# Expert results normed in slot order and written by an indirect DMA, in a two-layer decoder step

**Trace summary.** The page is one execution under the profiler, slowest core; times in us unless marked ns, Lnnn a source line. Parts: engine busy times, 40 slices in busy tenths (PEclk is TensorE's granted clock), DMA queues, the critical chain, the costliest instruction groups (busy, mean ns, idle before and its releaser), DMA issues.

```text
span 1403.0 us, 19745 instructions
## 1 busy us (share of the span) xinstructions
PE 1350.0 (96%) x7689; PEld 1121.5 (80%) x7689; DVE 1024.0 (73%) x1102; ACT 756.5 (54%) x775; POOL 134.4 (10%) x209
## 2 busy tenths in 40 slices
PE   7999999999898999999999999999899999999996
PEld 5888997789676888888887799779777788888884
DVE  3546857782568989898987356783658889898986
ACT  3435633433425876767676353332444777676765
POOL 5000236200000000000000014200000000000000
PEclk9999999999999999999999999999999999999998
DMA  9664464435964999999994455435984799999981
GB/s 321 205 235 151 150 195 116 126 128 229 368 251 158 346 354 348 347 347 355 340 369 129 150 176 188 132 118 170 374 322 165 255 367 343 349 341 343 358 323 38
DMA packets 102002, 353.67 MB, mean 252 GB/s; under 512 B 6368, under 2 KB 32496, under 8 KB 72224
## 3 DMA queue, kind: packets, MB, share of 16 engines
q1 hardware_dynamic: 97056, 336.09, 66.2%
q0 software_dynamic: 4864, 16.45, 3.4%
HBM read 332.85 MB, written 19.67 MB: 251 GB/s over the span
## 4 chain that ended last, share of the span: by engine, by line
PE 80%; DVE 10%; ACT 4%; DMA 4%; issue 1%; SPq 0%; POOL 0%; DVEq 0%; ACTq 0%; POOLq 0%
PE ps L1882 65%; DMA att_kt<-in_cache_mem_v 2%; DMA raw<-in_xattn_w_kv 1%; PE ps L2252 1%; PE ps L2462 1%; PE ps L2275 1%; DVE mix_s L1593 1%; PE ps L1891 1%; PE ps L2263 1%; DVE x L1313 1%; PE ps L1890 1%; DVE x L1310 1%; PE ps L1992 1%; DVE x L1276 1%; DVE stats L1289 1%
## 5 line engine op out<-in xcount | busy, mean ns | idle before, releaser
L1246 DVE TENSOR_TENSOR w_lo<-raw,w_hi 128x2048 fp32r<-128x2048 f32 x64 | 146.1, 2293 | 135.7 <-ACT w_hi L826 135.5
L1882 PE MATMUL ps<-w_hi,xt_hi 128*128 128x512 f32 x576 | 230.0, 399 | 6.0 <-DVE w_lo L1250 2.3
L1882 PE MATMUL ps<-w_hi,xt_lo 128*128 128x512 f32 x576 | 226.0, 392 | 0.0
L826 ACT ACTIVATE w_hi<-raw 128x2048 fp32r<-128x2048 f32 x64 | 121.8, 1912 | 151.0 <-PE ps L1882 91.5
L1882 PE MATMUL ps<-w_lo,xt_hi 128*128 128x512 f32 x512 | 200.9, 392 | 0.0
L1250 DVE TENSOR_TENSOR moe_lo<-moe_in_raw,w_hi 128x2048 fp32r<-128x2048 f32 x72 | 164.2, 2290 | 22.6 <-ACT w_hi L833 22.6
L1250 DVE TENSOR_TENSOR w_lo<-raw,w_hi 128x2048 fp32r<-128x2048 f32 x72 | 164.8, 2292 | 16.6 <-ACT w_hi L833 16.1
L833 ACT ACTIVATE w_hi<-moe_in_raw 128x2048 fp32r<-128x2048 f32 x72 | 138.1, 1918 | 56.4 <-PE ps L1882 56.4
L833 ACT ACTIVATE w_hi<-raw 128x2048 fp32r<-128x2048 f32 x72 | 137.5, 1912 | 14.8 <-PE ps L1882 14.8
L1882 PE MATMUL ps<-xt_hi,w_hi 128*128 128x320 f32 x448 | 138.6, 309 | 0.2
L1882 PE MATMUL ps<-xt_hi,w_lo 128*128 128x320 f32 x448 | 138.4, 309 | 0.0
(11 more groups left out here) (407 smaller groups left out, 2573.1 us busy)
## 6 DMA issues: line engine op xcount, KB each, us to landing
raw<-in_moe_w_gate SPq DMA_DIRECT2D x48, 1024.0 KB, 5.0
moe_in_raw<-in_moe_w_down SPq DMA_DIRECT2D x48, 1024.0 KB, 4.9
moe_in_raw<-in_moe_w_up SPq DMA_DIRECT2D x32, 1024.0 KB, 5.1
raw<-in_moe_w_up SPq DMA_DIRECT2D x32, 1024.0 KB, 5.6
raw<-in_hgrn_w_in SPq DMA_DIRECT2D x16, 1024.0 KB, 5.5
raw<-in_cache_mem_k SPq DMA_DIRECT2D x16, 1024.0 KB, 6.3
moe_in_raw<-in_moe_w_gate SPq DMA_DIRECT2D x16, 1024.0 KB, 5.2
raw<-in_moe_w_down SPq DMA_DIRECT2D x16, 1024.0 KB, 4.9
```

The source lines that it names most:

```text
L826: nc.scalar.activation(hi_at(hi_slot(k)), raw_at(r), ACT.Copy).then_inc(w_high, 1)
L1246: nc.vector.tensor_tensor(lo_at(slot_of(k)), raw_at(slot_of(k)), hi_at(hi_slot(k)).bitcast(F32), ALU.subtract).then_inc(w_low, 1)
L1882: ins = mm(out, lhs, rhs, start=start and n == 0, stop=stop and n == 2, skip_group_check=shared)
```

**Timings so far.**

| what | value |
|---|---|
| time, median of 3 runs | 1405.01 us (1404.9 to 1406.42) |
| the profiled execution: its time, its span | 1404.8 us, 1403.0 us |
| PE busy | 1350.0 us, 96% of the span |
| DVE busy | 1024.0 us, 73% |
| ACT busy | 756.5 us, 54% |
| chain that ended last | PE 80%, DVE 10%, ACT 4%, DMA 4% |
| DMA | 353.67 MB, mean 252 GB/s |

**Task.**

```python
DN_ALPHA = (2 * DEPTH) ** 0.25

def grouped_moe(x, router_w, router_bias, w_gate, w_up, w_down):
    ...
    for e in range(N_EXPERTS):
        h = jax.nn.silu(x @ w_gate[e]) * (x @ w_up[e])
        y = y + combine[..., e:e + 1] * (h @ w_down[e]).astype(F32)
    return y.astype(x.dtype)

def post_norm(x, h, g, b):
    z = (DN_ALPHA * x + h).astype(F32)
    mu = jnp.mean(z, axis=-1, keepdims=True)
    var = jnp.mean(jnp.square(z - mu), axis=-1, keepdims=True)
    z = (z - mu) * lax.rsqrt(var + LN_EPS)
    return (z * g.astype(F32) + b.astype(F32)).astype(x.dtype)

# in each layer l, last of three steps; the second layer's mixer then reads x
m = grouped_moe(x, router_w, router_bias, moe_w_gate[l], moe_w_up[l], moe_w_down[l])
x = post_norm(x, m, ln_g[l, 2], ln_b[l, 2])
```

**Change tried.** Results no longer go to token order on TensorE. `own_rows_scaled` makes `xa`, the gathered rows of the visit times ALPHA. When the visit is over, `row_sum` adds its PSUM banks to `xa`, and the sum is normed in slot order by ScalarE and VectorE during the next visit. GpSimd then writes the 128 rows to a DRAM table `x_next` by an indirect DMA with the visit's row numbers. The `side` uses "s" and "pt" are gone, and with them `y_hi`, `y_lo`, `pick_t`, the scaling of `x`, `tile_sums` and `tile_scale`; "own" gives visit 0 its own row numbers. Layer 1 loads `x` back from `x_next[0]`, behind four chunks of weights on the sync queue; the turns of `x` wait for that load, behind three memory chunks instead of two. The outputs `y_prompt` and `y_sample` are copied from `x_next[1]`, DRAM to DRAM. And the store of the prompt memory now comes after the loads of the first 12 weight chunks.

```diff
-SIDE = {1: ("s", 0), 3: ("s", 1), 5: ("s", 2), 7: ("s", 3), 9: ("s", 4), 11: ("s", 5),
-        12: ("pt", 0), 14: ("ix", 0), 20: ("t", 0), 21: ("t", 1)}
+SIDE = {5: ("own", 0), 14: ("ix", 0), 20: ("t", 0), 21: ("t", 1)}
+PICK_AFTER = 12
...
+            groups = None
+            dense(3, 2 * KV_BLOCKS[0], None)
             sp.wait_ge(xt_l, 8)
             for part in range(2):
                 sp.dma_start(mem_rows_kept[part], st_kv[("mem_hi", "mem_lo")[part]][:].bitcast(F32)).then_inc(mem_in[part], 16)
-            groups = None
-            done = 3
+            done = 2 * KV_BLOCKS[0]
...
+                if l == 1:
+                    dense(done, done + NR, groups)
+                    sp.wait_ge(mo[0]["out"], groups * 16)
+                    for t in range(TILES):
+                        sp.dma_start(x[0:live(t), t, :], x_next[0][1 + t * P:1 + t * P + live(t), :]).then_inc(x_in, 16)
+                    done += NR
...
-            for t in range(TILES):
-                sp.wait_ge(ln_done, TILES * (3 * LAYERS - 1) + t + 1)
-                rows = a["y_prompt"][0, t * P:(t + 1) * P, :] if t < 2 else a["y_sample"].rearrange("b t c -> (b t) c")
-                sp.dma_start(rows, x[0:live(t), t, :]).then_inc(y_out, 16)
-            sp.wait_ge(y_out, 16 * TILES)
+            sp.wait_ge(mo[1]["out"], nl * 16 + 16)
+            sp.dma_start(a["y_prompt"][0], x_next[1][1:1 + PROMPT, :]).then_inc(y_out, 16)
+            sp.dma_start(a["y_sample"].rearrange("b t c -> (b t) c"), x_next[1][1 + PROMPT:1 + NT, :]).then_inc(y_out, 16)
+            sp.wait_ge(y_out, 32)
...
+                def scatter(i):
+
+                    pool.wait_ge(s["z"], i * 3 + 2)
+                    nc.gpsimd.sem_inc(x_go, 1)
+                    nc.gpsimd.indirect_dma_start(x_next[l][:, :], bass.IndirectOffsetOnAxis(ap=row_out[:, 0:1], axis=0),
+                                                 x[:, 1, :], None).then_inc(s["out"], 16)
                 gather(0)
...
                 with pool.Fori(1, nl) as i:
+                    scatter(i)
                     gather(i)
+                scatter(nl)
+                scatter(nl + 1)
...
+                def row_sums(i):
+
+                    act.wait_ge(s["z"], i * 3)
+                    nc.scalar.activation(m["aside"][:], x[:, 0, :], ACT.Copy, scale=-1.0 / D, accum_out=mean_var[:, 0, 0:1]).then_inc(s["zs"], 1)
+                    act.wait_ge(s["zs"], i * 4)
+                    nc.scalar.activation(m["aside"][:], x[:, 0, :], ACT.Square, bias=mean_var[:, 0, 0:1], accum_out=mean_var[:, 0, 1:2]).then_inc(s["zs"], 1)
+
+                def row_rstd(i):
+
+                    act.wait_ge(s["zs"], i * 4 + 1)
+                    nc.scalar.activation(rstd[:, 0:1], mean_var[:, 0, 1:2], ACT.Ln, bias=ln_eps[:, 0:1], scale=1.0 / D).then_inc(s["zs"], 1)
+                    act.wait_ge(s["zs"], i * 4 + 2)
+                    nc.scalar.activation(rstd[:, 0:1], rstd[:, 0:1], ACT.Exp, scale=-0.5).then_inc(s["zs"], 1)
+
+                def own_rows_scaled():
+
+                    nc.scalar.activation(m["xa"][:], m["xg"][:], ACT.Copy, scale=ALPHA).then_inc(s["xa"], 1)
...
+                def row_sum(i, g):
+
+                    dve.wait_ge(w_used, at(base, g, GCH))
+                    dve.wait_ge(s["xa"], i)
+                    V_.tensor_tensor(x[:, 0, :].rearrange("p (a c) -> p a c", a=2), ps[:, 4:6, :],
+                                     m["xa"][:].rearrange("p (a c) -> p a c", a=2), ALU.add).then_inc(s["z"], 1)
+
+                def row_gain(i):
+
+                    dve.wait_ge(s["zs"], i * 4)
+                    V_.scalar_tensor_tensor(out=x[:, 1, :], in0=x[:, 0, :], scalar=mean_var[:, 0, 0:1], in1=ln_gb[:, 0, :],
+                                            op0=ALU.add, op1=ALU.mult).then_inc(s["z"], 1)
+
+                def row_norm(i):
+
+                    dve.wait_ge(s["zs"], i * 4 + 3)
+                    dve.wait_ge(s["z"], i * 3 + 1)
+                    V_.scalar_tensor_tensor(out=x[:, 1, :], in0=x[:, 1, :], scalar=rstd[:, 0:1], in1=ln_gb[:, 1, :],
+                                            op0=ALU.mult, op1=ALU.add).then_inc(s["z"], 1)
...
                     memory_chunk(db, groups, 0, 0, 4)
-                    for n in range(4):
-                        side(last + 1, "s", n, last * SIDES + 13 + n, (7, 6, 2, 3)[n])
                     memory_chunk(db, groups, 1, 0, 4)
-                    for n in range(4, 6):
-                        side(last + 1, "s", n, last * SIDES + 13 + n, (7, 6)[n - 4])
+                    pe.wait_ge(evac[1], (db + 1) // 2)
+                    pe.wait_ge(s["z"], last * 3 + 3)
+                    memory_chunk(db + 1, groups, 0, 0, 4)
+                    pe.wait_ge(x_in, 80)
                     turn_next(0)
-                    pe.wait_ge(evac[1], (db + 1) // 2)
-                    memory_chunk(db + 1, groups, 0, 0, 4)
-                    pe.wait_ge(s["read"], last * SIDES + 18)
                     turn_next(1)
                     memory_chunk(db + 1, groups, 1, 0, 2)
```

More of the change, by code:

```diff
@@ L168 @@
 X_AFTER = (1, 2, 3, 4)
-SKIPPED = 6
-SIDES = 11
+SIDES = 4
 KT_SLOTS = 5
 def side_start(i):
-    return SKIPPED + 4 if isinstance(i, int) and i == 0 else i * SIDES + 4
+    return 4 if isinstance(i, int) and i == 0 else i * SIDES + 5
 def key_copies(l, n, s):
@@ L192, in side_order @@
     for j, (what, n) in sorted(SIDE.items()):
-        if (what == "s" and first) or (what in ("ix", "t") and last):
+        if (what == "own" and not first) or (what in ("ix", "t") and last):
             continue
@@ L202, in x_rows, with norms @@
     return range(X_AFTER.index(db) * n, X_AFTER.index(db) * n + n) if db in X_AFTER else ()
+def norms(q):
+    return TILES * (q - q // 3)
 def ln_loaded(q):
@@ L292, in decoder_step @@
         row_ix = sb("row_ix", [P, 1], I32)
+        row_out = sb("row_out", [P, 1], I32)
+        x_next = [nc.dram_tensor(f"x_next_{l}", (1 + NT, D), F32, kind="Internal").ap() for l in range(LAYERS)]
         x_rows_out = [nc.dram_tensor(f"x_rows_{l}", (1 + NT, D), F32, kind="Internal").ap() for l in range(LAYERS)]
@@ L342, in decoder_step @@
             "rt": ([EXPERTS, TILES * P], F32),
-            "y_hi": ([P, D], F32R), "y_lo": ([P, D], F32R),
-            "pick": ([P, TILES, P], F32R), "pick_t": ([P, TILES * P], F32R), "cw": ([P, EPG], F32),
+            "xa": ([P, D], F32), "aside": ([P, D], F32),
+            "pick": ([P, TILES, P], F32R), "cw": ([P, EPG], F32),
             "sil": ([P, F], F32), "h": ([P, 2, F], F32),
@@ L393, in decoder_step @@
         mo = [{k: sem(f"mo{l}_{k}") for k in (
-            "xh", "xl", "side", "read", "p", "step", "xgh", "sil", "h", "t", "hth", "htl", "yh", "yl", "scaled", "xg_in")}
+            "xh", "xl", "side", "read", "p", "xgh", "sil", "h", "t", "hth", "htl", "xa", "z", "zs", "out", "xg_in")}
             for l in range(LAYERS)]
@@ L674, in load_ln @@
             def load_ln(q):
-                if q:
-                    pool.wait_ge(ln_done, TILES * q)
+                if q == 3:
+                    pool.wait_ge(mo[0]["z"], nl * 3 + 5)
+                    nc.gpsimd.sem_inc(x_go, 1)
+                elif q:
+                    pool.wait_ge(ln_done, norms(q))
                 pool.dma_start(ln_gb[:, 0, :], a["ln_g"][q // 3, q % 3].partition_broadcast(P)).then_inc(ln_in, 16)
@@ L798, in gather @@
                 def gather(i):
-                    pool.wait_ge(s["read"], side_start(i) + (3 if isinstance(i, int) else 9))
+                    pool.wait_ge(s["read"], side_start(i) + (3 if isinstance(i, int) else 2))
+                    pool.wait_ge(s["xa"], i + 1)
                     nc.gpsimd.sem_inc(x_go, 1)
@@ L857, in tile_rstd @@
             def tile_rstd(q, t):
-                act.wait_ge(ln_var, TILES * q + t + 1)
+                act.wait_ge(ln_var, norms(q) + t + 1)
                 rs = rstd[0:live(t), t:t + 1]
                 nc.scalar.activation(rs, rs, ACT.Ln).then_inc(act_step, 1)
[L861 to L875, removed]
+                act.wait_ge(act_step, norms(q) + t + 1)
                 nc.scalar.activation(rs, rs, ACT.Exp, scale=-0.5).then_inc(ln_rstd, 1)
@@ L1156, in side @@
                 def side(i, what, n, k, bank_no=7):
-                    if what in ("s", "ix"):
+                    if what in ("own", "ix"):
                         return
@@ L1177, in visit @@
                     if not first:
-                        sums_out(g)
+                        row_sums(i)
+                        own_rows_scaled()
                     uses = side_order(first, last_one)
@@ L1192, in visit @@
                                 side(i, what, n, side_start(i) + k + 1)
[L1193 to L1196, removed]
+                        if first and j == 2:
+                            own_rows_scaled()
                         if j + MH < GCH or not last_one:
@@ L1200, in visit @@
                             split_next(j + MH - GCH, g)
```

(98 more changed lines are left out.)

21 lines of the change are left out of this document (5 added, 16 removed).

**Estimate beforehand.** The prediction took TensorE to set the pace in the visits. Its terms, 14 us (visits) + 8 (start) - 3 (between the layers) - 1 (end), made 18 us less: 1387 us, with a range of 1375 to 1399.

**After the run.** The kernel now needs 1.4% more time.

The kernel after took 1424.32 us (median of four runs, 1422.2 to 1428.56) against 1405.26 us: 1.0139 times the time before, with a 95% interval of 1.0117 to 1.0161. It became slower by 19 us. The profiled execution took 1425.76 us, with a span of 1424.0 us.

A forecast was written before the change was run, and what follows sets the result against it.

The forecast's parts named there:

- the one on the visits: In the visits: TensorE sets the pace, so products that leave it save time; 14 us of 19 us counted.
- The products that go: In the visits: scatter products, 17 us over six visits, and pick matrix turns, 0.33 us in each of eight; 19 us.
- The 5 us that the prediction took off for the rate of the weights: In the visits: weights must come faster, estimated 374 GB/s against 361 GB/s, so 14 us of the 19 count.
- a slower clock at the start: At the start: after about 4.6 us of standstill TensorE runs 5 us at clock 0.52; later stores remove both, 8 us.
- its strongest way to a slower kernel: DMA can't exceed about 350 GB/s: each scatter adds 1.7 us to six visits; 1422 us; chance of slower 0.08.
- its 10 us of stall at the reload: Between the layers, in the 1422 us case: the reload of x stalls TensorE by 10 us.
- its tail 5 us longer: At the end, in the 1422 us case: the tail after the last product grows by 5 us.
- The start: At the start: with the stores later, TensorE's standstill behind a queued weight load and its slow clock go; 8 us saved.
- Between the layers: Between layers: 12 products leave, x returns some 20 us after the last product, memory chunks cover 17; 3 us lost, net.
- The end: After the last product: norming one tile, scatter and copy take about 19 us against 18 us; 1 us lost.

**Why the prediction was wrong.**

The forecast was 1387 us (1375 to 1399), 18 us less; measured were 1424.3 us, 19 us more.

**The main cause of the outcome.** The change puts the norming of a visit's rows at the head of the next visit, in the in-order queues of ScalarE and VectorE, ahead of the weight splits that TensorE needs next. In 13.2 us ScalarE does one split where TensorE wants one each 2.8 us, and VectorE's part of each split waits for ScalarE's; TensorE stands for 4.7 us in each of six visits, and then runs a few microseconds at a granted clock of 0.50. With exactly the same work, writes and table loads, but the norming placed behind the first splits, the kernel took 1390.65 us instead of 1424.3 us. That one move is worth 34 us, more than the whole loss against the kernel before. How much of it comes from the later place, how much from cutting the norming into three pieces, and how much from each of the two engines was not tested.

**The step that failed** is the one on the visits: that TensorE sets the pace there, and that "what leaves it there is time saved", 14 us. The products that go were sized rightly, up to rounding (17 us and 2.6 us are 19.6 us, not 19). With the norming moved and its table loads replaced by a straight-line formula, the visits took 19.6 us less than before the change. The 5 us that the prediction took off for the rate of the weights weren't needed. But the step asked only what TensorE loses, and not whether its two suppliers could keep up with the new order of their work. VectorE had little room in the kernel before (busy for 35.6 us of 40 us in the visits), ScalarE more (28.7 us), and at most four split chunks are kept ahead. Totals of busy time don't show the trouble: VectorE had less to do after the change, 998.6 us instead of 1024.0 us. What counted was how few splits were made in one stretch, one in 13.2 us.

In the visits this adds up, by each visit that follows another one: 74.0 us before, less 3.1 us of products and turns, plus 4.7 us of standstill, plus 2.7 us for 12 matmuls that take 5.5 us instead of 2.8 us at the lower clock, makes 78.3 us; measured were 78.5 us in three of the four intervals between visits, and 77.5 us in the first.

**Table loads.** They weren't in the sum at all. A visit that norms rows has three, of 1.28 us each: one for Ln, one for Exp, and one back to Silu. With them gone from the visits and the norming left in its place, the kernel took 1403.8 us, so about 20 of the 34 us can be had that way too. With the norming moved and the loads gone as well it took 1383.08 us, 41 us less and not 54: the two shares overlap, since either one shortens the same gap. The Trainium skill (ScalarE: Activation LUTs, section "Table sets: the hidden batching unit") says that Ln followed by Exp needs one load, as one set holds both. Here that is so only at the end of a layer, where the program asks for that set beforehand: one load of 1.28 us, and none between Ln and Exp. Inside the visits, where it doesn't, each of the two got its own. The same page (section "What ACT_TABLE_LOAD costs") gives 2.66 us for a switch of sets, of which 1.38 us are a drain. In this trace the next instruction starts 0.02 us after the 1.28 us of the load, so a switch in the visits costs half of what the page says.

**The clock.** The prediction counted on a slower clock at the start, where the later store removes it, and at the change of layers. The trace has it in the visits too: after standstills of 1.4 and 3.3 us the granted clock falls from 1.00 to 0.50, and it is back at 1.00 some 6 us after work began again. In the visits of the kernels with the norming moved, or without the table loads, the standstills were 1.5 us and shorter and it stayed at 1.00. The length of a standstill alone doesn't decide it: one of 2.09 us in layer 1 (at 913.7 us) was followed by a clock of 0.50 in the kernel before, and the same one was not in the kernel with the norming moved and no table loads (at 900.8 us). The Trainium skill (TensorE: Matmul & The Clock Gate, section "Part 1: The HAM clock gate (the "warmup" mystery)") tabulates these two levels, 1.2 and 2.4 GHz, and the trace agrees: it has no other.

**The rate of the DMA engines.** The prediction took 5 us off the gain of the visits, as 374 GB/s seemed close to a ceiling, and its strongest way to a slower kernel, 1422 us, was a ceiling near 350 GB/s. That time was nearly met, but not for that reason: its 10 us of stall at the reload were 6.3 us, its tail 5 us longer was 1.4 us shorter, and with the norming moved and no table loads the engines held 374 and 369 GB/s over 135 us, and a second scatter in each of the six visits made them only 1.3 us longer in all. The kernel before had itself moved 415 GB/s between 360 and 380 us, with other loads, which already spoke against a ceiling of 350. No run shows a greater loss in the visits from contention for DMA than those 1.3 us.

**The start** was right: 8 us forecast, 7.5 us found. With the later store as the only change, the kernel took 1397.75 us, and nothing of the gain was lost further on.

**Between the layers** the forecast of 3 us lost, net, was near: 4.2 us, partly by luck. It had `x` back 20 us after the last product, of which three chunks of the next layer's memory cover 17 us, so a stall of 3 us. The chunks did cover 17 us, but TensorE waited 6.3 us for `x`. The last scatter landed in 5.3 us, faster than the 7.9 us reckoned with, but the load of `x` took until 10 us after that, and the weights that the sync queue issued behind it came last. That is read from the traces and wasn't tested by a run.

**The end** was forecast 1 us longer and is 1.4 us shorter (17.1 us after the start of the last product, 18.5 us before). One normed tile instead of three pays for the scatter and the copy, and the scatter, reckoned at 7.9 us like the gather, was followed by the copy 3.3 us after its issue.

**What to carry to other kernels.**

Work that moves off the busiest engine lands in the queue of another, and there its place matters more than its total. Count, over each stretch in which a supplier has other work, how many supplies it delivers and how many the busiest engine wants: here one split in 13.2 us where one is wanted each 2.8 us, with at most four ahead. The longest single gap isn't enough to go by: 6.8 us without a split, and in the kernel with the norming moved 4.4 us, were both shorter than four chunks of 2.8 us, and TensorE still stood. In the first case another 4.4 us followed after a single split; in the second the timeline shows two earlier pieces of norming close before. Put such work behind the supplies that are needed next; that short pieces help too is likely, but no run shows it by itself. When an activation function is added inside a loop, count the table loads that it brings with it, also the one back.

**What the runs showed of the hardware.**

- Three 1.28 us table loads in a visit, for Ln, Exp and the return to Silu, where the same Ln and Exp behind a preload of their common set took one.
- TensorE's clock fell to 0.50 after a standstill of 3.3 us that followed one of 1.4 us, and didn't fall for 1.05 us, nor for 3.1 us in three pieces of 1.47, 0.34 and 1.29 us. After a standstill of 2.09 us it fell in the kernel before, and not in the one with the norming moved and no table loads.
- The 16 DMA engines of the core brought 374 GB/s over 65 us at a share of 0.98, in the kernel with the norming moved and no table loads, with an indirect gather and an indirect scatter of 0.5 MB in each visit. The indirect scatter of 128 rows of 4 KB landed 4.6 us after its issue (median), the gather 7.6 us. With the norming moved, the scatter falls together with more loads: a median of 8.8 us, and no wait of TensorE in the visits is put down to it.
